# One block for load, norm and gated projection; attention's norms merged with their output projection; a gate moved to the end of a step

**Profile.** How to read it: one execution, slowest core, us unless ns; L and a number is a source line. 1 busy time by engine, 2 the same in 40 slices (tenths; PEclk the granted TensorE clock), 3 DMA queues, 4 the chain that set the end, 5 groups by cost and what they waited for, 6 DMA issues and landing times. The chain is left out here.

```text
span 3709.5 us, 65784 instructions
## 1 busy us (share of the span) xinstructions
PE 3383.9 (91%) x28998; PEld 2811.6 (76%) x28998; DVE 1197.2 (32%) x2052; ACT 868.5 (23%) x1570; POOL 459.7 (12%) x375
## 2 busy tenths in 40 slices
PE   5999687889999999979999699998779899999997
PEld 3667344569999999945555499998345699999997
DVE  1099653241111111343344333432212411112114
ACT  2001234232121111201345233231211321111112
POOL 0000110002222222100010111111000112222121
PEclk8999798899999999989999799998678899999998
DMA  2113352111111111022233422321300111111111
GB/s 79 52 49 86 124 161 101 34 34 50 48 42 50 39 51 50 28 65 60 70 130 107 102 47 46 61 47 36 122 0 0 40 40 53 38 54 46 38 52 67
DMA packets 174969, 222.33 MB, mean 60 GB/s; under 512 B 104771, under 2 KB 126020, under 8 KB 173796
## 3 DMA queue, kind: packets, MB, share of 16 engines
q1 hardware_dynamic: 162260, 174.42, 16.5%
q0 software_dynamic: 12432, 43.80, 3.3%
HBM read 180.63 MB, written 37.55 MB: 59 GB/s over the span
## 5 line engine op out<-in xcount | busy, mean ns | idle before, releaser
L2512 PE MATMUL f_out<-f_u_hi,f_weights_hi 128*128 128x352 f32 x2112 | 686.8, 325 | 26.0 <-POOL f_weights_lo L2487 24.8
L2513 PE MATMUL f_out<-f_u_lo,f_weights_hi 128*128 128x352 f32 x2112 | 679.8, 322 | 0.0
L2514 PE MATMUL f_out<-f_u_hi,f_weights_lo 128*128 128x352 f32 x2112 | 679.1, 322 | 0.0
L2487 POOL TENSOR_TENSOR f_weights_lo<-f_weights,f_weights_hi 128x1024 fp32r<-128x1024 f32 (+2 forms) x168 | 323.1, 1924 | 1740.3 <-ACT f_weights_hi L2534 1740.3
L1357 PE MATMUL rf_out<-rf_mixed,rf_weights 128*128 128x352 f32 (+2 forms) x1344 | 413.8, 467 | 23.7 <-DVE rf_mixed L1516 23.7
L2512 PEld LDWEIGHTS f_out<-f_u_hi,f_weights_hi 128*128 128x128 f32 x2112 | 398.2, 189 | 31.8 <-POOL f_weights_lo L2487 26.5
L2513 PEld LDWEIGHTS f_out<-f_u_lo,f_weights_hi 128*128 128x128 f32 x2112 | 399.2, 189 | 0.0
L2514 PEld LDWEIGHTS f_out<-f_u_hi,f_weights_lo 128*128 128x128 f32 x2112 | 398.1, 189 | 0.0
L1357 PEld LDWEIGHTS rf_out<-rf_mixed,rf_weights 128*128 128x128 f32 (+2 forms) x1344 | 246.9, 186 | 185.5 <-issue 49.4
L2595 DVE TENSOR_TENSOR f_product<-f_out,f_gate 128x352 f32<-128x352 f32 x132 | 69.1, 524 | 860.5 <-PE f_out L2514 857.8
L2512 PE MATMUL f_out<-f_inner_hi,f_weights_hi 128*128 128x352 f32 x1056 | 341.4, 323 | 4.0 <-DVE f_inner_lo L2606 4.0
(11 more groups left out here) (355 smaller groups left out, 4436.2 us busy)
## 6 DMA issues: line engine op xcount, KB each, us to landing
f_weights<-in_w_gu SPq DMA_DIRECT2D x88, 512.0 KB, 3.5
f_weights<-in_w_down SPq DMA_DIRECT2D x48, 256.0 KB, 2.6
rf_weights<-in_w_rkv SPq DMA_DIRECT2D x24, 512.0 KB, 3.6
f_weights<-in_w_down SPq DMA_DIRECT2D x32, 320.0 KB, 2.9
all_hT<-in_x SPq DMA_DIRECT2D x2, 4224.0 KB, 13.3
all_hT<-in_cache_k SPq DMA_DIRECT2D x32, 256.0 KB, 4.8
all_hT<-in_cache_k POOLq DMA_DIRECT2D x32, 256.0 KB, 4.2
all_hT<-in_cache_v SPq DMA_DIRECT2D x32, 256.0 KB, 4.0
```

The source lines that it names most:

```text
L2487: pool.tensor_tensor(lo[:, s, :w], raw[:, s, :w], hi[:, s, :w].bitcast(F32), ALU.subtract).then_inc(lo_ready, 1)
L2512: pe.matmul(out, hi[:, s, w], x_hi, start=(k == 0), stop=False)
L2513: pe.matmul(out, hi[:, s, w], x_lo, start=False, stop=False)
L2514: last = pe.matmul(out, lo[:, s, w], x_hi, start=False, stop=(k == parts - 1))
```

**Old kernel.**

| | us |
|---|---|
| median of three runs | 3701.88 |
| the profiled execution | 3711.42 |
| its span in the profile | 3709.5 |
| PE busy (share of the span) | 3383.9 (91%) |
| DVE busy | 1197.2 (32%) |
| ACT busy | 868.5 (23%) |
| POOL busy | 459.7 (12%) |

**Reference program.**

```python
# layer 0
u = rmsnorm(h, norm_mix[0])
q, k, v, gv, gg = split(u @ w_in_ab)
o = attend(rope(q), rope(k), v)
o = rmsnorm(o, subln, 1e-5) * (1 - lam_init)            # per head, over 128
glu = gv * sigmoid(gg)
y = depthwise_conv(concat(buf, glu), w)                  # 31 taps, causal
c = silu(layernorm(y + b, ln_g, ln_b))                   # over 512 channels
h = h + concat(o, c) @ w_out_ab
h = h + (silu(f @ w_gate) * (f @ w_up)) @ w_down         # f = rmsnorm(h)
# layer 1, the end of the mixer: groupnorm over each head of 64
out = ((yn * lnx_g + lnx_b + bonus) * g) @ wo ;  g = sigmoid(xg @ g1) @ g2
h = h + out
```

**Change tried.** Three places change. First, the load, the first norm and the gated projection become one block, `load_norm_glu`. The input comes in 8 DMAs of one tile behind the constants, squares start per tile, the first product waits for each normed tile alone, the weight DMAs are issued behind the input on the same queue, and DVE does the first 57 taps of the convolution between the products of tiles 1 to 3 (`EARLY_TAPS`; 13 ahead of each tile, 3 after its first and second chunk). The remaining 67 taps are spread over the 42 steps of `queries_keys_values`. Second, `finish_mix` and `add_projection` become one block, which goes chunk by chunk: the norms of chunk n + 1 lie between the projection steps of chunk n. All weights and the residual are loaded at its start. Third, in `finish_heads` PE's `gates(s - 4)` goes from behind `mean_sum(s)` to the end of the step.

```diff
+EARLY_FIRST, EARLY_BETWEEN = 13, 3
+EARLY_TAPS = (BT - 1) * (EARLY_FIRST + 2 * EARLY_BETWEEN)
...
+def load_norm_glu(nc, hT, cst, vec, K, uT, glu, acc, A):
...
+                sp.dma_start(cst[:], A["cst"]).then_inc(cst_in, 16)
+                for k in range(KD):
+                    sp.dma_start(hT[:, k], A["x"][:, k]).then_inc(x_in[k], 16)
+                sp.dma_start(vec[:], A["vec"]).then_inc(vec_in, 16)
+                for i in range(2 * BT):
+                    if i >= 2:
+                        sp.wait_ge(chunk_done, (i - 1) * NCH)
+                    sp.dma_start(st.slots[:, i % 2], A["w_glu"][i]).then_inc(st.loaded[i % 2], 16)
...
+                        for k in range(KD):
+                            if i == 0:
+                                pe.wait_ge(normed, n * KD + k + 1)
+                            last = pe.matmul(st.banks[s * NCH + n][:, :TC], st.slots[:, s, k * P:(k + 1) * P],
+                                             uT[:, k, chunk(n)], start=(k == 0), stop=(k == KD - 1))
...
+                for t in range(BT):
+                    if t:
+                        dve.wait_ge(product_done, t * NCH)
+                        taps(at, EARLY_FIRST)
+                        at += EARLY_FIRST
                     for n in range(NCH):
+                        dve.wait_ge(chunk_done, (2 * t + 1) * NCH + n + 1)
+                        dve.wait_ge(gate_ready, t * NCH + n + 1)
+                        dve.tensor_tensor(glu[:, t, LEAD + n * TC:LEAD + (n + 1) * TC], st.banks[NCH + n][:, :TC], gate[:, n],
+                                          ALU.mult).then_inc(product_done, 1)
+                        if t and n < 2:
+                            taps(at, EARLY_BETWEEN)
+                            at += EARLY_BETWEEN
...
-                    for x in spread(BT * CW, STEPS, step):
...
+                    for x in spread(BT * CW - EARLY_TAPS, STEPS, step):
+                        conv_tap(dve, EARLY_TAPS + x, glu, acc, w_conv, tap, EARLY_TAPS)
...
+def finish_mix(nc, mixT, glu, K, vec, hT, rstd, A):
...
+                for m in range(KD):
+                    sp.dma_start(w_out[:, m], A["w_out"][m]).then_inc(weights_in, 16)
                 sp.dma_start(hT[:], A["x"]).then_inc(reloaded, 16)
...
+                means(0)
+                head_sums(0)
+                variances(0)
+                for w in range(NCH * KD):
+                    n, m = divmod(w, KD)
+                    project(w)
+                    if n + 1 < NCH:
+                        if m == 0:
+                            means(n + 1)
+                        if m == 1:
+                            head_sums(n + 1)
+                        if m == 2:
+                            variances(n + 1)
...
                     if s < UNITS_:
                         mean_sum(s)
-                    if 0 <= s - GATE < UNITS_:
-                        gates(s - GATE)
                     if s >= LAG:
                         project(s - LAG)
                     if 0 <= s - 1 < UNITS_:
                         var_sum(s - 1)
+                    if 0 <= s - GATE < UNITS_:
+                        gates(s - GATE)
```

More of the change, by code:

```diff
@@ L220, in multiply @@
                        self.chunk_done, tiles)
[L223 to L260, removed]
 BY_TILE = [(m, n) for m in range(KD) for n in range(NCH)]
@@ L329, in _ @@
             @block.scalar
             def _(act):
[L331 to L334, removed]
+                for k in range(KD):
+                    act.wait_ge(x_in[k], 16)
+                    if k >= 2:
+                        act.wait_ge(summed, k - 1)
+                    act.activation(sq[:, k % 2], hT[:, k], ACT.Square).then_inc(squared, 1)
                 for n in range(NCH):
[L336 removed]
+                    act.wait_ge(summed, KD)
+                    act.activation(rstd[:, chunk(n)], sums[n][:, :TC], ACT.Ln, scale=1.0 / D,
+                                   bias=K.norm_eps).then_inc(logged, 1)
@@ L337, in _ @@
                 for n in range(NCH):
-                    norm.root(act, n)
+                    act.wait_ge(logged, n + 1)
+                    act.activation(rstd[:, chunk(n)], rstd[:, chunk(n)], ACT.Exp, scale=-0.5).then_inc(rooted, 1)
+                for t in range(BT):
+                    for n in range(NCH):
+                        act.wait_ge(chunk_done, 2 * t * NCH + n + 1)
+                        if t:
+                            act.wait_ge(product_done, (t - 1) * NCH + n + 1)
+                        act.activation(gate[:, n], st.banks[n][:, :TC], ACT.Sigmoid).then_inc(gate_ready, 1)
@@ L398, in store_or_load, with taps @@
[L398 to L406, removed]
-                sp.wait_ge(moved, 16 * len(moves))
+                w_conv = vec[:, VEC.at["conv_w"]]
+                at = 0
+                def taps(first, count):
+                    for x in range(first, first + count):
+                        conv_tap(dve, x, glu, acc, w_conv, tap, 0)
@@ new lines, in roots, with gates @@
+                def roots(n):
+                    for x in (AH, *range(AH)):
+                        act.wait_ge(logged, ALL * (n + 1))
+                        act.activation(stat[:, x], stat[:, x], ACT.Exp, scale=-0.5).then_inc(rooted, 1)
+                def gates(n):
+                    for c in range(BT):
+                        act.wait_ge(conv_normed, BT * n + c + 1)
+                        act.activation(mixT[:, AH + c, chunk(n)], mixT[:, AH + c, chunk(n)], ACT.Silu,
+                                       bias=cbt[:, c:c + 1], scale=cg[:, c:c + 1]).then_inc(gated, 1)
```

361 lines of the change are left out of this document (196 added, 165 removed).

**Outcome.** The edit saved 3.2% of the run time.

The changed kernel took 3582.82 us (median of four runs, 3579.74 to 3585.16) against 3701.97 for the kernel before on the same chip: ratio 0.9675, 95% interval 0.9658 to 0.9691. I had predicted 3570 us, range 3546 to 3605. The profiled execution took 3585.16 us, its span 3583.5.

A forecast was written before the change was run, and what follows sets the result against it. The prediction took a chain to bound the kernel: PE waits for engines that wait for PE. Gains of 26.0, 14.2, 23.4 and 68.2, together 131.8 us off 3711.42, gave 3579.6, less 9.54 over the median 3570 us; range 3546 to 3605.

The forecast's parts named there:

- it took 9.54 more than the median: Sum's last step: the profiled execution before lay 9.54 us over the median, so 3579.6 became 3570.
- Part 1: Start of the program: first gated product at 28.9 us instead of 54.91, a gain of 26.0 us.
- Part 2: Convolution taps between gated products: sample rounds start at 369.4, not 383.65, attention at 380.6; gain 14.2 us.
- four sample rounds come late next: Edge to attention: with the taps moved, the four sample rounds are late next, still not covered by PE.
- Part 3: Norms merged with the projection after attention: first product at 637.8 instead of 676.54; gain 23.4 us, no new wait.
- the prediction's list of signs: What would show the forecast, such as the merged norm block's first product 18.6 us behind its start.
- Rival B: Merged norm block: ACT's chain for chunks 1 and 2 stalls PE, +23 us, 3593 us; chance 0.10.
- The term put at nothing: First feed-forward and layer 1 up to its heads: forecast gain 0 us.
- Part 4: Gates at the step's end in `finish_heads`: 25.4 us ahead of the projection, 44.1 in it, -1.3 at the end; 68.2.
- Neither state looks stable; I take the middle, 5.6, for 7 steps: `finish_heads` ahead of the projection: steps of 5.6 us, between 6.6 at the low clock and 4.45 at the high.
- Rival A: Projection in `finish_heads`: the clock falls at every new wait, 8 times 3.2 us, 3604 us; chance 0.18.
- C: Merged norm block and `finish_heads`: PE stays at 1.2 GHz, slower than before, 3862 us; chance 0.02.
- D: All changed places: nothing moves, because what is hidden now was hidden before; chance 0.01.

The follow-up runs named there:

- old norms: Changed kernel with the norms behind attention and the output projection as two blocks again, as in the kernel before: 3598.71 us, ratio 0.9710 to the kernel before.
- norm first: Changed kernel with VectorE's order in each step of the mixer's end add, norm, centring instead of centring, add, norm: 3536.70 us, ratio 0.9553 to the kernel before.
- two longer waits: Changed kernel with two or four spare VectorE operations ahead of the centring, waits of 2.01 and 2.88 us: 3596.45 and 3616.61 us.
- gate back: Changed kernel with the gate matmuls of layer 1's mixer end back behind the mean sum: 3641.28 us, ratio 0.9829 to the kernel before.
- store in pieces alone: Changed kernel with the output store of the values split into pieces, sample rounds left where they were: 3583.54 us, one run.
- add first: Changed kernel with VectorE's add of the projection ahead of the centring in each step: 3564.82 us, ratio 0.9633 to the kernel before.
- no early taps: Changed kernel with no convolution taps between the gated products, all 124 spread over the 42 later steps: 3592.08 us, ratio 0.9699 to the kernel before.
- gate alone: Kernel before with only the gate matmuls moved to the step's end: 3643.10 us, ratio 0.9841 to the kernel before.
- early sample rounds: Changed kernel with sample rounds ahead of the last value block's wait: 3581.83 us; also with the store in pieces and VectorE's order add, norm, centring: 3530.52 us.

**Why the prediction was right, and where it wasn't.**

**Range, sign and mechanisms** held: every wait forecast is where it was forecast. 12.8 us lie between 3570 and 3582.8. 5.6 of them are between the profiled executions (3579.6 forecast, 3585.16 measured; 131.8 against 126.0 in the spans). The other 7.2 are the step "it took 9.54 more than the median": I took that off, but the profiled execution after stood only 2.3 over its own median. An offset of one execution isn't a property of the kernel; the last section has one place that alone can make such a difference. And the 5.6 are small in part by luck: the rows of the table are off by +3.1, +0.1, +1.8, -3.9, -8.1 and +1.2.

**Part 1** (26.0; 29.1): the first square started at 6.24 and the first sum at 7.47, not 8.4. I had added a table load and a square (2.43 us) behind the tile, but the load needs no data and ran at 0.88. From the first product to the last gated one it took 115.6 us against 117.1 before, at a granted clock of 0.99 over this stretch against 0.97. The eleven traces with this start have the first product between 27.5 and 29.2 us, and this one is the earliest, so some of the 3.1 over the forecast is luck. No run undoes part 1 alone: its 29 us rest on the traces.

**Part 2** (14.2; 14.3): right in size and in cover by the traces, with the taps taken out as well (14.2). Its sentence that the four sample rounds come late next was half right: the store of the values stands beside them, 3.6 us shorter, and took their place when they were gone.

**Part 3** (23.4; 25.2 with attention's own length, which was the same in both): the first product came 19.08 us behind the block's start as worked out (19.0; the 18.6 in the prediction's list of signs doesn't fit its own sum), and no projection waited behind it. Rival B is out: ScalarE's chain of a chunk isn't seen by PE. Both table loads, for Ln and for Exp, are in the timeline of the new block:

```profile
583.45 1.28 ACT L1155 ACT_TABLE_LOAD   x1
587.09 1.28 ACT L1162 ACT_TABLE_LOAD   x1
```

So the sum did right to follow the trace. The Trainium skill, "ScalarE: Activation LUTs", section "Table sets: the hidden batching unit", has one load for the pair; this case's trace doesn't agree, with two of 1.28 us.

**The term put at nothing** (0; -3.9), the first feed-forward and layer 1 up to its heads: 1.7 us of it are the longer feed-forward behind the merged block (experiment on the old norms). Most of the rest lies in layer 1, where the stretch from the first product of `ch_in` to that of `sc_b_ar` took 459.2 to 465.2 us over all thirteen traces, 463.6 before and 465.2 after: scatter that I hadn't priced.

**Part 4** (68.2; 60.1) holds the term that was wrong. In "Neither state looks stable; I take the middle, 5.6, for 7 steps" the low-clock state was stable. Its two first steps took 4.86 and 5.54 and the other five 6.91, my bound of 6.6 and a little more; 49.2 us from the gates of step 6 to the first product where the same cuts of the forecast give 42.3. A ring of waits through VectorE that leaves PE idle for 1.25 us in each 6.9 kept PE at 1.2 GHz; norm first took the ring away, and the clock stayed at 1.00. In the projection the forecast was 87.3 and the trace shows 87.6: wait 1.14 (1.2), step 8.87 (8.7), clock 0.97 (1.00). That the sums meet so well is luck: the steps with a wait took 1.2 us more than forecast and the one fall 1.7, but the rise of the clock in the first projection cost 0.8 and not 3.3. Of the remaining 1 us, 0.7 lies ahead of the gates of step 6 and 0.3 in the closing steps.

**Rival A** (0.18) would have had the clock fall at each of 8 waits; it fell at one, in other traces with this code at one or two. The two longer waits show that its mechanism is real and only the size was missing: 4 of 8 at 2.0 us, 8 of 8 at 2.9. The Trainium skill, "TensorE: Matmul & The Clock Gate", section "A second HAM failure mode: psum-queue depth-cycling", describes such swings; by the runs here it cost 2 us at a wait of 1.14 and 20 us at 2.88. **C and D** are out: the clock in the new block of norms was 0.99 and all three parts moved PE's next product.

**What to carry to other kernels.**

Where an engine waits a little in every step, write down the ring of waits through it: moving work behind the wait shortens the ring (59 us here), but an order on the other engine in which nothing that is ready stands behind something that waits for this very step opens it (46 us more, for three lines in another order). When a short step is priced between a low and a high clock, the kernel before shows it low, and the ring's wait is still in it, take the low one, not the middle. A wait of a microsecond alone doesn't say so: in the long steps of the projection the clock mostly held over 1.14 us. And ahead of a block's end look for all that ends there: the second latest may be nearly as late, and taking the latest alone away shows little.

**What the runs showed of the hardware.**

**The clock falls by degrees of waiting.** With 7.5 us of PE work per step, a wait of 1.14 us lowered it in 1 or 2 of 8 steps (six traces), 2.0 in 4, 2.9 in 8 (one trace each). The size of the wait isn't all: ahead of the projection in the changed kernel, in steps with 3.0 us of work at the high clock, it fell after two waits of 1.85 and 1.84 us and then stayed at 0.50 with a wait of 1.25 in each step.

**Attention has more than one course with the same instructions.** From its first product to the next block's first sum it took 225.1 to 225.5 us in seven profiles (before, changed, gate back, old norms, both longer waits, store in pieces alone), 217.9 to 218.4 in four (add first, norm first, no early taps, gate alone), 222.9 and 224.2 in the two with early sample rounds. Windows of the changed kernel and of add first, from 120 us behind attention's start:

```profile
471.44:531.44 60.00, 52.40 (x324) 31.80 (x322) 26.92 (x64) 20.52 (x51) 9.13 (x17) 0.91 0.45 142
```

```profile
473.10:533.10 60.00, 49.86 (x336) 29.57 (x328) 28.17 (x66) 23.29 (x57) 10.78 (x20) 1.00 0.52 166
```

The clock is 0.91 in one and 1.00 in the other, for code that is the same up to there. So two executions can differ by 7 us here without any edit ahead of it, and a gain below that wants the trace of the place beside the time. What picks the course isn't shown.
